# Clearing a part's semaphores on five engines instead of one

## The edit

In `end_part()` the list of semaphores is dealt out in turn: SyncE clears every fifth from the first, ScalarE every fifth from the second, and so on for VectorE, TensorE and GpSimd. All five lists stand in the same block, and the block still ends with the engines meeting. Nothing else of the program is changed.

```diff
             with nc.Block() as block:
                 @block.sync
                 def _(sp):
-                    for s in part_sems:
+                    for s in part_sems[0::5]:
                         sp.sem_clear(s)
+
+                @block.scalar
+                def _(act):
+                    for s in part_sems[1::5]:
+                        act.sem_clear(s)
+
+                @block.vector
+                def _(dve):
+                    for s in part_sems[2::5]:
+                        dve.sem_clear(s)
+
+                @block.tensor
+                def _(pe):
+                    for s in part_sems[3::5]:
+                        pe.sem_clear(s)
+
+                @block.gpsimd
+                def _(pool):
+                    for s in part_sems[4::5]:
+                        pool.sem_clear(s)
             for s in part_sems:
                 nc.release_semaphore(s)
             part_sems.clear()
```

## The program it belongs to

```python
for layer in range(DEPTH):                      # DEPTH = 2
    hl = modulate(rms_norm(x, g_mix[layer]), mod[:, 0], mod[:, 1])
    hc = modulate(rms_norm(xc, g_mix[layer]), mod_c[0], mod_c[1])
    out_l, out_c = token_mixers(hl, hc, ...)
    x = x + mod[:, 2] * out_l
    hl = modulate(rms_norm(x, g_ffn[layer]), mod[:, 3], mod[:, 4])
    if need_ctx:                                # layer 0 only
        xc = xc + mod_c[2] * out_c
        hc = modulate(rms_norm(xc, g_ffn[layer]), mod_c[3], mod_c[4])
        y = moe_ffn(jnp.concatenate([hc, hl], axis=1), *moe)
        ...
    else:
        x = x + mod[:, 5] * moe_ffn(hl, *moe)
return rms_norm(x, g_final)
```

## Where the time went without the edit

| | |
|---|---|
| time, median of 3 (lowest, highest) | 2858.04 us (2855.96, 2858.28) |
| time of the profiled execution | 2855.76 us |
| its span | 2853.9 us |
| busy share of TensorE matmul, weight load | 79%, 47% |
| busy share of VectorE, ScalarE, GpSimd | 35%, 21%, 8% |
| mean granted TensorE clock | 0.884 |
| mean rate of the transfers | 230 GB/s |

### Profiler output for the unedited kernel

One profiled execution on the slowest core, in us unless ns is written; L12 is line 12 of the kernel. 1 busy time (PEld: TensorE's weight loads), 2 busy tenths in 40 slices (PEclk: granted clock), 3 DMA queues, 4 the chain that ended last, 5 costly groups with the idle time before them and its releaser, 6 DMA issues. The chain is left out here.

```text
span 2853.9 us, 32251 instructions
## 1 busy us (share of the span) xinstructions
PE 2244.1 (79%) x11946; PEld 1350.8 (47%) x11946; DVE 1000.4 (35%) x1979; ACT 591.2 (21%) x1190; POOL 214.7 (8%) x204
## 2 busy tenths in 40 slices
PE   5998886679997889998989159975698696777761
PEld 3886544468875444333333058854486332222220
DVE  3412554753433432111111562255664331111114
ACT  2323342033322111111111032233253110000000
POOL 0000000000000111111111500000000010111002
PEclk7999996889998889999999679976799898888995
DMA  5212562026614179999999632200143699999994
GB/s 231 89 46 103 192 233 94 30 89 250 251 74 175 45 274 401 420 419 418 412 409 401 218 136 75 94 39 0 45 162 133 262 358 420 420 418 417 415 381 151
DMA packets 102254, 656.48 MB, mean 230 GB/s; under 512 B 17552, under 2 KB 17552, under 8 KB 45136
## 3 DMA queue, kind: packets, MB, share of 16 engines
q1 hardware_dynamic: 74160, 578.85, 50.4%
q0 software_dynamic: 27936, 75.54, 7.0%
HBM read 614.96 MB, written 65.57 MB: 238 GB/s over the span
## 5 line engine op out<-in xcount | busy, mean ns | idle before, releaser
L2004 PE MATMUL banks<-weights,gatheredT 128*32 128x512 f32 (+2 forms) x3000 | 535.4, 633 | 97.9 <-DMA weights<-in_wexp 87.8
L2004 PEld LDWEIGHTS banks<-weights,gatheredT 128*32 128x32 f32 (+2 forms) x3000 | 173.4, 127 | 435.3 <-issue 432.3
L2027 PE MATMUL banks<-weights,actT 128*32 128x512 f32 (+2 forms) x1144 | 252.0, 644 | 46.1 <-DMA weights<-in_wexp 28.5
L2099 DVE COPY actT<-banks 128x256 f32<-128x256 f32 x73 | 31.0, 424 | 607.6 <-PE banks L2014 607.6
L332 PE MATMUL banks<-weights_r,hT_high 128*128 128x512 f32 (+1 forms) x592 | 229.6, 388 | 0.0
L2061 ACT ACTIVATE silu<-banks 128x256 f32<-128x256 f32 x73 | 28.1, 385 | 613.4 <-PE banks L2004 613.4
L2027 PEld LDWEIGHTS banks<-weights,actT 128*32 128x32 f32 (+2 forms) x1144 | 73.8, 130 | 152.4 <-issue 150.4
L2106 DVE COPY hT<-banks 128x512 f32<-128x512 f32 x73 | 50.5, 691 | 265.4 <-PE banks L2027 265.2
L1978 POOL DMA_INDIRECT y_rows<-hT,slot_row x73 | 73.7, 1009 | 927.2 <-DVE hT L2106 907.8
L330 PE MATMUL banks<-hT_high,weights_high_in 128*128 128x512 f32 (+1 forms) x336 | 127.4, 379 | 15.0 <-DVE weights_r L359 15.0
L1909 POOL TENSOR_TENSOR weights<-weights 128x256 f32<-128x256 f32 x6 | 10.4, 1726 | 1582.7 <-ACT weights L1877 1582.7
(11 more groups left out here) (407 smaller groups left out, 3655.5 us busy)
## 6 DMA issues: line engine op xcount, KB each, us to landing
weights<-in_wexp SPq DMA_DIRECT2D x328, 1024.0 KB, 27.7
weights<-in_wseq SPq DMA_DIRECT2D x44, 2048.0 KB
more_weights<-in_wexp SPq DMA_DIRECT2D x56, 1024.0 KB, 27.4
weights<-in_wseq SPq DMA_DIRECT2D x14, 3072.0 KB
y_rows<-constants SPq DMA_DIRECT2D x4, 5632.0 KB, 25.1
h_rows<-weights SPq DMA_DIRECT2D x6, 512.0 KB, 3.0
weights<-in_wseq SPq DMA_DIRECT2D x2, 1088.0 KB
x_resident<-in_x SPq DMA_DIRECT2D x1, 2048.0 KB, 18.4
```

The source lines that it names most:

```text
L2004: last = T.matmul(PS[at:at + many, 2 + p, :], b.xT[:, p, 4 * c + k, at:at + many], weights(rank, c, k), start=c == k == 0, stop=c == 1 and ...
L2027: last = T.matmul(PS[at:at + many, 4 + j, :], b.acT[:, p, k, at:at + many], weights(rank, 2, 2 * k + j), start=k == 0, stop=k == 1)
L2099: V.tensor_copy(b.acT[:, p].rearrange("p k t -> p (k t)"), PS[:, 6, 0:2 * P]).then_inc(s_at, 1)
```

## Forecast, written ahead of the run

The prediction took SyncE's serial semaphore clears at four ends of a part as setting the end: 2858.0 - 13.3 (251 fewer clears) + 0.8 (a slower engine) = 2845.5 us, between 2842 and 2851.

## Measured

The edit hardly moved the run time (-0.31%).

| | before | after |
|---|---|---|
| time, median of 22 runs each (lowest to highest), us | 2853.84 (2838.89 to 2861.73) | 2843.93 (2831.97 to 2854.16) |
| ratio, 95% interval | | 0.9969 (0.9956 to 0.9982) |
| profiled execution, its span, us | 2855.76, 2853.9 | 2849.93, 2848.0 |
| mean granted TensorE clock | 0.884 | 0.882 |
| the four gaps in which semaphores are cleared, us | 6.27, 4.56, 5.37, 4.54 = 20.74 | 2.89, 2.37, 2.67, 2.31 = 10.24 |

The kernel became 0.31% faster: 2853.84 x 0.0031 = 8.8 us, with an interval of 5.1 to 12.6 us. The gaps shrank by 10.5 us, which lies in that interval.

The account below looks back on a forecast made before the run.

Parts of the forecast that it names:

- The gaps lie whole on the path: Four clearing gaps, together 20.7 us: no other engine busy, every engine behind them, so all of it sets the end.
- The engines clear beside each other: Ends of parts: longest lists 19, 14, 17 and 14, so 64 clears instead of 315; 13.3 us go at SyncE's pace.
- way to the other side: Ends of parts: five engines take turns, 315 clears still cost 0.053 us each, added lists 0.3 us a boundary: 2859 us.
- What SyncE's clears cost: Four gaps less meetings of say 0.9 us each: 5.4, 3.7, 4.5 and 3.6 us left, 0.052 to 0.059 us a clear.
- What the longest list costs: Ends of parts after the change: 64 clears at 0.053 us if engines match SyncE, with 0.8 us added in the sum.
- Some engine may be slower by half: Longest lists at the ends of parts: 64 x 0.027 = 1.7 us come back; the sum counts 0.8 us.
- The sum of the two: Whole kernel: 13.3 us saved by fewer clears in a row, 0.8 us returned for a slower engine.
- Nothing from TensorE's clock: Gaps after TensorE's matmuls: clock still falls to its lower level, norm work leaves TensorE idle long enough; nothing counted.

Follow-up runs that it names:

- the run with one other engine each: Kernel before, one engine alone clearing at each end of a part: ScalarE 91, TensorE 70, VectorE 84, GpSimd 70 semaphores in turn; 2849.1 us, a single time.

## Looking back

### Why the prediction was right in its direction and too large in its size

The main cause of the gain: at the four ends of a part SyncE cleared 315 semaphores one after another, 18.34 us in which every other engine waited; dealt to five engines the clears take 7.84 us, the time of the slowest, TensorE. That is 10.5 us less idle time on the path that sets the end, and the kernel took 8.8 us less (5.1 to 12.6). A gap here is the idle time of all engines at one end of a part: the clears, and the engines' meetings around them.

- **The gaps lie whole on the path.** Right. With SyncE alone clearing everything five times, the gaps grew by 76.0 us and the time by 72.8 us (60.3 to 85.4).
- **The engines clear beside each other.** Right. 1,575 clears made gaps of 96.8 us in all on SyncE alone and 40.7 us on five engines. The prediction's way to the other side, that the five engines take turns at the semaphores and nothing is saved, did not occur.
- **What SyncE's clears cost.** Near, and too low. The prediction took 0.053 us for each, 315 x 0.053 = 16.7 us. It had put the meetings of the engines at 0.9 us a gap; what that leaves of its four gaps is 17.2 us, or 0.055 us for a clear. The trace has 18.34 us of clears, 0.058 us for each, and 0.60 us of meetings in each gap.
- **What the longest list costs.** This is the step that failed: "Some engine may be slower by half". The prediction counted 64 x 0.053 us for the longest lists, plus half of the 1.7 us that an engine slower by half would add, 4.2 us in all. TensorE takes 0.119 to 0.121 us from one clear to the next, twice SyncE's 0.058, alone as well as among five, and its 63 clears made 7.84 us. With the deal over the four other engines the gaps shrank further, from 10.2 to 9.0 us, though each of their lists grew by about a quarter.
- **The sum of the two.** The longest list was put 3.6 us too low and SyncE's clears 1.6 us too low, and these errors act against each other: the gaps shrank by 18.34 - 7.84 = 10.5 us, where 16.7 - 4.2 = 12.5 were forecast.
- **Nothing from TensorE's clock.** Right at the first gap, where it was followed: that gap now passes at a granted clock of 1.00, but the clock is back at 0.50 when the norm's first matmuls run, as before the change.
- **The time itself.** 2845.5 us was predicted and 2843.93 us measured. That it came so near is luck in part: the forecast took 12.5 us off 2858.04 us, the median of 3 runs of the kernel before, and over 22 runs that kernel's median is 2853.84 us. The same 12.5 us off that would have been 2841.3 us, 2.6 us too low.

### What to carry to other kernels

Semaphore upkeep between two meetings of all engines is pure serial time, though the profile counts none of it as busy: look for idle time that all engines share, multiply the clears by the distance from start to start, and deal them out. Deal by each engine's own pace and not evenly, because the meeting waits for the slowest: here an even deal gave TensorE as many clears as the others at twice SyncE's price. Leaving TensorE out took the four gaps from 10.2 to 9.0 us. By the paces measured for the five engines (next section) a deal in proportion would need some 4.6 us for the clears, and so gaps of some 7.0 us; that is an estimate and was not run. The trace calls the instruction a range clear; whether one of them could clear several of these semaphores was not tried either.

For an effect of 0.3% a pair of profiled executions proves nothing: here the gaps differed by 10.5 us and the two spans by 5.9, and single times of the kernel before spread over 23 us. Multiply the disputed cost by five and time that.

### What the runs showed of the hardware that was not expected

A clear has a price of the engine that issues it: from start to start 0.058 us on SyncE, 0.065 on GpSimd, 0.066 on ScalarE, 0.084 on VectorE, 0.120 on TensorE. TensorE's distance is most often 0.117 us, at a granted clock of 1.00 and of 0.50 alike.

VectorE's 0.084 us against ScalarE's 0.066 is a ratio of 1.27. The Trainium skill, "Advanced Engine Details and Errata", section "Clock Domains", puts the sequencer of VectorE at 0.96 GHz and those of the other four at 1.2 GHz on this chip, a ratio of 1.25: with that the trace agrees for this pair. It is no more than a hint, as SyncE's 0.058 us and ScalarE's 0.066 differ too, at what would be the same clock. It would also make TensorE's sequencer as fast as ScalarE's, so the clock of the sequencer does not account for 0.120 us; why TensorE needs so long was not found out.

The row of clears has lone stalls. In the kernel before, one distance near the end of the first list was 0.41 us, where most are 0.056 to 0.059 and no other is over 0.1. With SyncE clearing everything five times there are 11 such distances, of 0.37 to 0.41 us, and within each list they lie exactly 128 clears apart. In these twelve cases a packet on the transfer queue that the profile calls "instruction" starts 1.0 to 1.3 us behind the clear before the stall. Part 3 of the page (packets, MB, share of the 16 engines) counts ten such packets more for 1,260 clears more, in the kernel before and in that run:

```profile
q14 instruction: 61, 0.50, 0.1%
...
q14 instruction: 71, 0.58, 0.1%
```

That is one packet for 126 clears. So these stalls belong to the loading of the clears' own code, as far as their places and the packets tell; no run changed that alone. In the kernel after, TensorE's four lists have two distances of 0.21 us, with no such packet near them. What those are is open.

The stretches between the gaps scatter more than the change is worth. The one from the first norm to the first end of a part, windows of the run with one other engine each:

```profile
36.77:864.00 827.23, 712.98 (x3522) 541.83 (x3522) 382.86 (x768) 243.83 (x510) 0.00 (x0) 0.92 0.35 133
```

and of the run without TensorE:

```profile
36.85:882.00 845.15, 733.06 (x3522) 557.14 (x3522) 383.15 (x768) 243.84 (x510) 0.00 (x0) 0.89 0.34 130
```

The same matmuls took 713 us in one and 733 us in the other, at a granted clock of 0.92 and 0.89, and the stretch 18 us more. Nothing that the two kernels do differently comes before the end of this stretch. The same shows over whole executions: of the 22 of the kernel after, the 8 with the lowest mean granted clock (0.880 to 0.884) took 2847.3 to 2854.2 us and the 9 with the highest (0.889 to 0.894) 2832.0 to 2847.8. Why the clock is granted differently from one execution to the next stays open.
